# Input loads, the embedding's projection and the softplus chain moved in a two-block transformer kernel

## The chip, the core and the metric

The kernel runs on one core of a Trainium2 chip. The metric is the device time of one execution in microseconds, the median of several runs. TensorE multiplies matrices into eight PSUM banks, ScalarE and VectorE work on tiles of 128 partitions, GpSimd (POOL) and SyncE (SP) issue transfers. Each engine works through its own queue in order, and the program orders them against each other with semaphores.

## The reference, cut to what matters

The kernel computes two transformer blocks on a (256, 2048) input in fp32. The change touches the first block alone:

```
hn = rms_norm(h, g_mix_pre)
u = hn @ w_in                                  # q, k, v, xr, yg
attn = neighborhood_attention(q, k, v, rpb)
rec = rglru_bidirectional(xr, ..., lam) * gelu(yg)
    # r_gate, i_gate = sigmoid(einsum(conv(xr), w_a / w_i) + b)
    # log_a = -8 * r_gate * softplus(-lam)
mixed = concatenate([rms_norm(attn), rms_norm(rec)]) @ w_out
h = h + rms_norm(mixed, g_mix_post)
fn = rms_norm(h, g_ffn_pre)
ff = (silu(fn @ w_ffn_gate) * (fn @ w_ffn_up)) @ w_ffn_down
h = h + rms_norm(ff, g_ffn_post)
gate = sigmoid(rms_norm(h, g_ple_pre) @ w_ple_gate)
ple = p @ w_ple_proj                           # (256, 256) @ (256, 2048)
h = h + rms_norm(gate * ple, g_ple_post)
```

The second block (a modulated norm, two kinds of attention, and a layer of 16,384 experts) is not touched.

## The kernel before, in words

All weights pass through TensorE in chunks of 128 x 2048 fp32 (1 MB). A chunk is loaded by the SP queue into one of four ring slots (raw_load, L743), and a load into a slot waits until the chunk four places before has been multiplied. ScalarE rounds the chunk to a high part (upper_in, L1488), VectorE subtracts that from the chunk for a low part (lower_in, L2090), and TensorE multiplies both with the high and low part of the activations. For a stationary chunk TensorE first does the sixteen products with the high part, then the sixteen with the low part (high_pass L440, low_pass L445).

The first block's chunks are numbered: 0 to 7 are xr, then q, k, v, yg, the output projection (wout, from N_IN = 40, sixteen chunks), then 88 chunks of gate/up, then down. Outputs of successive stationary chunks go to banks 0 to 3 in turn; the transposes use banks 4 to 7.

**The start.** SP loads the first half of the projection weights, the two tiles of x, the second half of the projection weights, and then the chunks. TensorE works three panels of the embedding's projection (pproj_panel, L862; a panel is 512 columns for both halves of the tokens, and does not depend on x), turns the first four pieces of the normed x (x1_turn), works the fourth panel and goes on with chunk 0, into which the other twelve transposes are woven. ScalarE and VectorE norm half of the tokens each, copy the panels' results out of PSUM (ple_out, ple_out_v), make the high and low part of chunks 0 and 1, and of the turned x. Ahead of all this VectorE does thirteen small instructions of the softplus series on 128 x 16 (L2065 to L2072), for which ScalarE supplies an Exp (L1469).

After that comes a loop over the chunks that is the same on each engine. In step n VectorE sums chunk n - 1's output (x_sum, L2172), does the convolution of that block (conv, L2118), and then makes the low part of chunk n + 3. TensorE does the gate matmuls of block n - 2 (gates, L898) right after chunk n, for n = 2 to 9; they wait for the convolution of that block. The loop's step n is also where ScalarE makes the high part of chunk n + 3.

The projection's result is stored to DRAM by POOL (L3019), since its place in SBUF is needed, and read back after the down projection. The store is followed on the POOL queue by sixteen transfers of the attention bias.

**The norm ahead of gate/up.** After wout's last chunks, which end with the second half of the tokens, VectorE and ScalarE form mixed, its norm, the residual sum and its norm, first for one half of the tokens and then for the other; TensorE waits for the last piece (h3_normed, L991), turns the result, and weaves the other transposes into the first chunk of gate/up. The last pieces that VectorE takes from the banks (mixed_in, L2279) are the second half's last two columns. In gate/up VectorE also sums the modulation of the second block (ada), whose pieces POOL stores.

## Time and the profile before

| what | value |
|---|---|
| median of 3 runs | 3170.28 us (3170.25 to 3170.77) |
| the profiled execution, its time | 3166.81 us |
| its span, first to last instruction | 3165.1 us |
| TensorE busy | 3084.6 us, 97% of the span |
| VectorE busy | 2263.1 us, 72% |
| ScalarE busy | 1429.5 us, 45% |
| memory traffic | 754.23 MB, 238 GB/s over the span |

Start times in the profile are microseconds from the start of the span. PE is TensorE's matmuls, PEld its weight loads, DVE VectorE, ACT ScalarE. A note in brackets behind an instruction is how long its engine had stood idle before it, and which engine, tile and line released it.

### The profile page before, as it was taken

What the parts mean: (1) busy time and instruction counts of PE and PEld (TensorE: products, weight loads), DVE (VectorE), ACT (ScalarE), POOL (GpSimd) and SP (SyncE); (2) the same over time, 40 slices, a digit from 0 to 9 for tenths busy, and PEclk for the clock granted to TensorE, in tenths of its full rate; (3) what the DMA queues carried; (4) which work ended last, traced back from release to release, by engine and by line L of the source; (5) the groups of instructions that cost most, each with busy time, mean ns of one, the idle gap of its engine ahead of it and who ended that gap; (6) DMA issues with size and microseconds to landing.
All of it is one profiled execution on the core that took longest, in us unless ns stands there. A gap on an engine that the chain in (4) does not pass through costs nothing.

```text
span 3165.1 us, 43074 instructions
## 1 busy us (share of the span) xinstructions
PE 3084.6 (97%) x16124; PEld 2642.1 (83%) x16124; DVE 2263.1 (72%) x2675; ACT 1429.5 (45%) x1439; POOL 710.7 (22%) x513
## 2 busy tenths in 40 slices
PE   8999899999999998999979999999999999999997
PEld 7888788888888876888779888888888888888886
DVE  7766788888888978556788888766665555555556
ACT  5556544444444455446554444444444343443432
POOL 1100000000000000000002888888880110011100
PEclk9999999999999999999989999999999999999999
DMA  8444577777789865784435777888876667666763
GB/s 280 176 172 182 227 279 277 276 280 276 277 300 347 310 246 181 265 319 148 159 127 180 235 211 219 264 256 258 258 225 236 244 245 253 243 250 246 253 238 113
DMA packets 195358, 754.23 MB, mean 238 GB/s; under 512 B 53826, under 2 KB 53858, under 8 KB 124850
## 3 DMA queue, kind: packets, MB, share of 16 engines
q1 hardware_dynamic: 129988, 664.86, 58.0%
q0 software_dynamic: 55904, 70.92, 8.2%
q10 hardware_dynamic: 9360, 17.04, 1.4%
q8 instruction: 65, 1.06, 0.1%
q14 instruction: 41, 0.34, 0.0%
HBM read 714.82 MB, written 37.93 MB: 238 GB/s over the span
## 4 chain that ended last, share of the span: by engine, by line
PE 90%; DVE 5%; ACT 2%; issue 2%; DMA 2%; DVEq 0%; ACTq 0%; SPq 0%
PE bank L440 26%; PE bank L428 15%; PE bank L430 15%; PE bank L429 15%; PE bank L445 14%; ACT ffn_hi L1493 1%; DMA ring<-in_first 1%; PE bank L870 1%; DVE raw_lo L2094 0%; PE bank L560 0%; PE bank L907 0%; DMA ring<-in_pgate 0%; PE bank L434 0%; DMA ring<-in_wo_pq 0%; DVE raw_lo L2363 0%
## 5 line engine op out<-in xcount | busy, mean ns | idle before, releaser
L2808 DVE TENSOR_TENSOR part_lo<-ring,ffn_hi 128x2048 fp32r<-128x2048 f32 x256 | 587.0, 2293 | 329.9 <-ACT ffn_hi L1976 327.3
L440 PE MATMUL bank<-h_both,ffn_hi 128*128 128x512 f32 x3440 | 820.7, 391 | 0.2 <-ACT ffn_hi L1680 0.2
L1976 ACT ACTIVATE ffn_hi<-ring 128x2048 fp32r<-128x2048 f32 x252 | 483.5, 1919 | 619.4 <-PE bank L445 397.2
L440 PEld LDWEIGHTS bank<-h_both,ffn_hi 128*128 128x128 f32 x3440 | 633.0, 188 | 124.3 <-ACT ffn_hi L1680 0.6
L3128 POOL DMA_INDIRECT weight_dram<-misc x256 | 558.8, 2183 | 87.6 <-issue 75.2
L428 PE MATMUL bank<-ffn_hi,coef_hi 128*128 128x512 f32 x1024 | 398.4, 389 | 1.0 <-DVE coef_lo L2959 1.0
L429 PE MATMUL bank<-part_lo,coef_hi 128*128 128x512 f32 x1024 | 398.4, 389 | 0.0
L430 PE MATMUL bank<-ffn_hi,coef_lo 128*128 128x512 f32 x1024 | 398.4, 389 | 0.0
L2094 DVE TENSOR_TENSOR raw_lo<-ring,ffn_hi 128x2048 fp32r<-128x2048 f32 (+1 forms) x131 | 297.8, 2277 | 111.4 <-ACT ffn_hi L1493 110.4
L1493 ACT ACTIVATE ffn_hi<-ring 128x2048 fp32r<-128x2048 f32 x133 | 254.7, 1916 | 264.5 <-DMA ring<-in_first 99.3
L1680 ACT ACTIVATE ffn_hi<-ring 128x2048 fp32r<-128x2048 f32 x87 | 166.8, 1919 | 262.6 <-DMA ring<-in_gateup 260.5
L445 PEld LDWEIGHTS bank<-h_both,part_lo 128*128 128x128 f32 x2048 | 262.6, 191 | 10.0
L445 PE MATMUL bank<-h_both,part_lo 128*128 128x256 f32 x2048 | 265.7, 283 | 0.0
L2258 DVE SCALAR_TENSOR_TENSOR misc<-misc,cact 128x512 f32<-128x512 f32 x300 | 224.5, 748 | 15.2 <-DVE misc L2258 1.4
L428 PEld LDWEIGHTS bank<-ffn_hi,coef_hi 128*128 128x128 f32 x1024 | 192.2, 188 | 41.3 <-issue 1.4
L430 PEld LDWEIGHTS bank<-ffn_hi,coef_lo 128*128 128x128 f32 x1024 | 192.2, 188 | 40.0
L429 PEld LDWEIGHTS bank<-part_lo,coef_hi 128*128 128x128 f32 x1024 | 192.2, 188 | 39.9
L2363 DVE TENSOR_TENSOR raw_lo<-ring,ffn_hi 128x2048 fp32r<-128x2048 f32 x87 | 198.5, 2282 | 1.4 <-ACT ffn_hi L1680 1.4
L3063 POOL DMA_DIRECT2D mod_dram<-misc x20 | 9.8, 488 | 803.4 <-DVE misc L2272 803.4
L445 PEld LDWEIGHTS bank<-h_both,raw_lo 128*128 128x128 f32 x1392 | 178.4, 191 | 6.8
L3141 POOL DMA_DIRECT2D misc<-weight_dram x64 | 34.6, 540 | 662.7 <-DVE coef_lo L2959 574.1
L445 PE MATMUL bank<-h_both,raw_lo 128*128 128x256 f32 x1392 | 180.5, 283 | 0.0
(450 smaller groups left out, 4862.0 us busy)
## 6 DMA issues: line engine op xcount, KB each, us to landing
ring<-in_u_table SPq DMA_DIRECT2D x128, 1024.0 KB, 4.9
ring<-in_v_table SPq DMA_DIRECT2D x128, 1024.0 KB, 4.8
misc<-in_w_ada SPq DMA_DIRECT2D x192, 512.0 KB, 5.6
ring<-in_gateup SPq DMA_DIRECT2D x88, 1024.0 KB, 4.8
ring<-in_first SPq DMA_DIRECT2D x56, 1024.0 KB, 4.8
ring<-in_down SPq DMA_DIRECT2D x44, 1024.0 KB, 7.5
ring<-in_stream SPq DMA_DIRECT2D x40, 1024.0 KB, 4.9
ring<-in_wo_pq SPq DMA_DIRECT2D x32, 1024.0 KB, 4.8
```

Of the source, the lines that this page charges most:

```text
L428: nc.tensor.matmul(out, hi, x_hi, start=start, stop=False)
L429: nc.tensor.matmul(out, hi, x_lo, start=False, stop=False)
L430: return nc.tensor.matmul(out, lo, x_hi, start=False, stop=stop)
L440: nc.tensor.matmul(out[:, 0:2 * S], hi[:, k * P:(k + 1) * P], x_pair(k), start=k == 0, stop=False)
L445: m = nc.tensor.matmul(out[:, S:2 * S], lo[:, k * P:(k + 1) * P], x_hi[:, k, :], start=False, stop=k == KD - 1)
L1493: a.activation(ffn_hi[n % PARTS], ffn_raw[n % RAW], ACT.Copy).then_inc(sem("hi_ready"), 1)
L1976: a.activation(part_hi[j % PARTS], raw[j % RAW], ACT.Copy).then_inc(sem("hi_ready"), 1)
L2094: i = v.tensor_tensor(raw_lo[n % RAW][:, cs], ffn_raw[n % RAW][:, cs], ffn_hi[n % PARTS][:, cs].bitcast(F32), ALU.subtract)
L2258: i = v.scalar_tensor_tensor(out=acc, in0=ring_[:, s, :], scalar=cact[:, k:k + 1], in1=acc, op0=ALU.mult, op1=ALU.add)
L2363: v.tensor_tensor(raw_lo[j % RAW], ffn_raw[j % RAW], ffn_hi[j % PARTS].bitcast(F32), ALU.subtract)\
L2808: v.tensor_tensor(part_lo[j % PARTS], raw[j % RAW], part_hi[j % PARTS].bitcast(F32), ALU.subtract).then_inc(sem("lo_ready"), 1)
L3128: g_.indirect_dma_start(out=places, out_offset=bass.IndirectOffsetOnAxis(ap=gstage[:, t, k:k + 1], axis=0), in_=wstage[:, t, k:k + 1], in_ ...
```

## The change

Six edits:

1. SP loads both tiles of x first, then the first half of the projection weights (columns 0 to 1023). The second half is loaded much later, into another place, between the chunks of wout.
2. TensorE works panel 0 ahead of the transposes and panel 1 after the first four. Panels 2 and 3 (late_panel) come after wout's last chunk, ahead of the wait for the norm; they use banks 0 to 3, which the norm's pieces must have left.
3. ScalarE makes the high part of chunk 0 only ahead of the turned x, and those of chunks 1 and 2 behind it. VectorE does the low part of chunk 1 as a whole behind the turned x, then its two copies of panel 1, then the low part of chunk 2.
4. Softplus: the Exp comes behind ScalarE's chunk 2, and the thirteen small instructions behind VectorE's low part of chunk 2, ahead of the loop. Before, they stood ahead of x.
5. ScalarE copies the late panels out: one copy ahead of a root of the norm and one behind it for the second half of the tokens, two between its first chunks of gate/up. TensorE's first four chunks of gate/up wait for one of these copies each.
6. POOL stores the first half of the result where it stored all of it, and the second half behind the first piece of the modulation; VectorE waits for that store after the first eight chunks of gate/up.

```diff
@@ -180,6 +180,8 @@
         xrT = big[:, 8448:8448 + RB * XP].rearrange("p (b s) -> p b s", b=RB)
         pproj_w = big[:, 0:2 * CH].rearrange("p (j c) -> p j c", j=2)
         pproj_out = big[:, 2 * CH:4 * CH].rearrange("p (t c) -> p t c", t=T)
+        pproj_w2 = big[:, 6144:6144 + CH]
+        pproj_out2 = big[:, 8192:8192 + T * 1024].rearrange("p (t c) -> p t c", t=T)
         mixed1 = big[:, 2048:6144].rearrange("p (t c) -> p t c", t=T)
         hidT = big[:, :].rearrange("p (f s) -> p f s", f=KF)
         ple = big[:, 0:T * D].rearrange("p (t c) -> p t c", t=T)
@@ -721,10 +723,9 @@
 
         @block.sync
         def _(sp_):
-            sp_.dma_start(pproj_w[:, 0, :], io["pproj"][0]).then_inc(sem("pproj_in"), 16)
             for t in range(T):
                 sp_.dma_start(nat[:, t, :], io["x"][0, t * P:(t + 1) * P, :]).then_inc(sem("x_in"), 16)
-            sp_.dma_start(pproj_w[:, 1, :], io["pproj"][1]).then_inc(sem("pproj_in2"), 16)
+            sp_.dma_start(pproj_w[:, 0, :], io["pproj"][0]).then_inc(sem("pproj_in"), 16)
 
             def ada_load(j, g, ada_to=ada_ring):
 
@@ -762,6 +763,8 @@
             ada_early(5, 1)
             raw_load(N_IN + 12, io["first"][N_IN + 12])
             ada_early(6, 2)
+            sp_.wait_ge(multiplied, N_IN + 1)
+            sp_.dma_start(pproj_w2, io["pproj"][1]).then_inc(sem("pproj_in2"), 16)
             for n in range(N_IN + 13, N_IN + 16):
                 raw_load(n, io["first"][n])
             ada_early(8, 2)
@@ -861,30 +864,38 @@
 
             def pproj_panel(c):
 
-                pe.wait_ge(sem("pproj_in2" if c // 2 else "pproj_in"), 16)
-                if c >= 2:
-                    pe.wait_ge(sem("ple_copied" if c == 2 else "ple_copied_v"), 2)
+                pe.wait_ge(sem("pproj_in"), 16)
                 for t in range(T):
                     for k in range(2):
-                        at = (c % 2) * 2 * BAND + k * BAND
-                        m = pe.matmul(bank[(2 * c + t) % 4][:, :], pT[:, k, t * P:(t + 1) * P],
-                                      pproj_w[:, c // 2, at:at + BAND], start=k == 0, stop=k == 1)
+                        at = c * 2 * BAND + k * BAND
+                        m = pe.matmul(bank[2 * c + t][:, :], pT[:, k, t * P:(t + 1) * P],
+                                      pproj_w[:, 0, at:at + BAND], start=k == 0, stop=k == 1)
                 m.then_inc(sem("pproj_done"), 1)
+
+            def late_panel(c):
+
+                pe.wait_ge(sem("pproj_in2"), 16)
+                for t in range(T):
+                    pe.wait_ge(taken, out_no("wout", 8) + (5, 7, 6, 8)[2 * c + t])
+                    for k in range(2):
+                        at = c * 2 * BAND + k * BAND
+                        m = pe.matmul(bank[2 * c + t][:, :], pT[:, k, t * P:(t + 1) * P],
+                                      pproj_w2[:, at:at + BAND], start=k == 0, stop=k == 1)
+                    m.then_inc(sem("pproj_late"), 1)
 
             def x1_turn(k):
                 for t in range(T):
                     m = pe.transpose(bank[4 + k % 4][:, t * P:(t + 1) * P], nat[:, t, k * P:(k + 1) * P], ident[:, :])
                 m.then_inc(sem("x_turned"), 1)
 
-            for c in range(3):
-                pproj_panel(c)
+            pproj_panel(0)
             pe.wait_ge(sem("consts_in"), 16 * 2)
             pe.wait_ge(sem("ones_set"), 1)
             pe.wait_ge(sem("x_normed"), 1 + T)
             for k in range(4):
                 x1_turn(k)
-            pproj_panel(3)
-            pe.wait_ge(sem("ple_copied"), 3)
+            pproj_panel(1)
+            pe.wait_ge(sem("ple_copied"), 1)
             wait_lo(pe, 0)
             for k in range(KD):
                 ks = slice(k * P, (k + 1) * P)
@@ -915,9 +926,9 @@
 
             for n in range(1, 24):
                 if n == 1:
-                    pe.wait_ge(sem("ple_copied"), 4)
+                    pe.wait_ge(sem("ple_copied"), 2)
                 if n in (2, 3):
-                    pe.wait_ge(sem("ple_copied_v"), n + 1)
+                    pe.wait_ge(sem("ple_copied_v"), n - 1)
                 stationary_chunk(pe, ("xr", "q", "k")[n // 8], n % 8, x1_hi, x1_lo, pair=x1_pair)
                 if 2 <= n < 10:
                     gates(0, n - 2)
@@ -987,6 +998,8 @@
                     m.then_inc(sem("mixed_half"), 1)
             for n in range(N_IN + 13, N_IN + 16):
                 wout_chunk(n, (1,)).then_inc(multiplied, 1)
+            late_panel(0)
+            late_panel(1)
 
             pe.wait_ge(sem("h3_normed"), 2 * T)
 
@@ -1005,6 +1018,8 @@
                     turning = first and j == 0
                     pe.wait_ge(sem("lo_ready" if turning else "hi_ready"), SPLIT_GU + j + 1 + 8 * it)
                     wait_bank(pe, "gateup", j, it, 8)
+                    if first and j < 4:
+                        pe.wait_ge(sem("ple_late"), j + 1)
                     if not turning:
                         high_pass(out_bank("gateup", j), ffn_hi[j % PARTS], h3_pair)
                         pe.wait_ge(sem("lo_ready"), SPLIT_GU + j + 1 + 8 * it)
@@ -1463,10 +1478,6 @@
         def _(a):
             steps = Steps(a, "act_step")
             a.dma_start(pT[:, :, :], io["pT"]).then_inc(sem("pT_in"), 16)
-            a.wait_ge(sem("cols_in"), 16)
-
-            a.wait_ge(sem("softplus_in"), 1)
-            a.activation(sp[:, 1, :], sp[:, 0, :], ACT.Exp, scale=-1.0).then_inc(sem("softplus_exp"), 1)
             a.wait_ge(sem("ones_set"), 1)
             a.activation(st[:, 30:31], ones[:, 0:1], ACT.Sqrt)
 
@@ -1506,22 +1517,23 @@
 
             a.wait_ge(sem("x_in"), 16 * T)
             a.activation(resid[:, 1, :], nat[:, 1, :], ACT.Square, accum_out=st[:, 1:2]).then_inc(sem("x_normed"), 1)
-            ple_out(0)
-            ple_out(1)
             root()
             a.wait_ge(sem("root_taken"), 1)
             a.activation(nat[:, 1, :], nat[:, 1, :], ACT.Copy, scale=st[:, 17:18]).then_inc(sem("x_normed"), 1)
             upper_in(0)
-            upper_in(1)
+            ple_out(0)
+            a.wait_ge(sem("cols_in"), 16)
             x_gain = gain("g_mix_pre")
             for k in range(KD):
                 a.wait_ge(sem("x_turned"), TURN_AT["n1"] + k + 1)
                 a.activation(x1_hi[:, k, :], bank[4 + k % 4][:, 0:S], ACT.Copy, scale=x_gain(k)).then_inc(
                     sem("x_hi_out"), 1)
                 if k == 3:
-                    ple_out(4)
-            ple_out(5)
+                    ple_out(1)
+            upper_in(1)
             upper_in(2)
+            a.wait_ge(sem("softplus_in"), 1)
+            a.activation(sp[:, 1, :], sp[:, 0, :], ACT.Exp, scale=-1.0).then_inc(sem("softplus_exp"), 1)
 
             recA, recB = nat[:, 0, :], nat[:, 1, :]
             recU, recH = aux[:, 0, :], aux[:, 1, :]
@@ -1661,10 +1673,20 @@
                                          accum_out=ssq[:, t, c:c + 1])
                         i.then_inc(sem("ssq_in"), 1)
 
+            def ple_late(n):
+
+                a.wait_ge(sem("pproj_late"), n + 1)
+                a.activation(pproj_out2[:, n % 2, n // 2 * BAND:(n // 2 + 1) * BAND], bank[n][:, :], ACT.Copy).then_inc(
+                    sem("ple_late"), 1)
+
             for t in range(T):
                 mixed_squares(4 + 2 * t, t, 2)
                 mixed_squares(5 + 2 * t, t, 3)
+                if t == 1:
+                    ple_late(0)
                 root(t, 2 + t, 1)
+                if t == 1:
+                    ple_late(1)
                 resid_squares(0, (t,))
                 root(t, 2 + t, 1)
                 a.wait_ge(sem("root_taken"), 2 + t)
@@ -1707,6 +1729,8 @@
 
             for j in range(1, PARTS):
                 ffn_upper(j)
+                if j < 3:
+                    ple_late(j + 1)
             with loop(a, KF // 4 - 1) as it:
                 gated(it, 8)
             gated(KF // 4 - 1, 4)
@@ -2061,6 +2085,43 @@
             lam = cols[:, COLS["lam"]:COLS["lam"] + 2 * RB]
             link(v.tensor_scalar(sp[:, 0, :], lam, -1.0, None, ALU.mult))
             v.tensor_tensor(sp[:, 0, :], sp[:, 0, :], lam, ALU.max).then_inc(sem("softplus_in"), 1)
+            v.wait_ge(sem("x_in"), 16 * T)
+            link(v.tensor_tensor_reduce(resid[:, 0, :], nat[:, 0, :], nat[:, 0, :], 1.0, 0.0, ALU.mult, ALU.add, st[:, 0:1]))
+            v.wait_ge(sem("x_normed"), 1)
+            roots(D, EPS)
+            v.memset(mxs[:, 0, 0:1], 0.0).then_inc(sem("root_taken"), 1)
+            v.tensor_scalar(nat[:, 0, :], nat[:, 0, :], st[:, 16:17], None, ALU.mult).then_inc(sem("x_normed"), 1)
+
...
+            v.wait_ge(sem("x_normed"), 1 + T)
+
...
+            lower_in(0)
+            x_gain = gain("g_mix_pre")
+            for k in range(KD):
+                v.wait_ge(sem("x_hi_out"), TURN_AT["n1"] + k + 1)
+                v.scalar_tensor_tensor(out=x1_lo[:, k, :], in0=bank[4 + k % 4][:, 0:S], scalar=x_gain(k),
+                                       in1=x1_hi[:, k, :].bitcast(F32), op0=ALU.mult, op1=ALU.subtract).then_inc(
+                    sem("x_lo_out"), 1)
+            lower_in(1)
+            ple_out_v(2)
+            ple_out_v(3)
+            lower_in(2)
             v.wait_ge(sem("softplus_exp"), 1)
             link(v.tensor_scalar(sp[:, 2, :], sp[:, 1, :], 2.0, None, ALU.add))
             link(v.reciprocal(sp[:, 2, :], sp[:, 2, :]))
@@ -2070,47 +2131,6 @@
             for m in (13, 11, 9, 7):
                 link(v.tensor_tensor(sp[:, 3, :], sp[:, 3, :], sp[:, 2, :], ALU.mult))
                 link(v.tensor_scalar(sp[:, 3, :], sp[:, 3, :], 1.0 / m, None, ALU.add))
...
-            ple_out_v(2)
-            ple_out_v(3)
-            v.wait_ge(sem("x_normed"), 1 + T)
-
...
-            lower_in(0)
-            lower_in(1, 0)
-            x_gain = gain("g_mix_pre")
-            for k in range(KD):
-                v.wait_ge(sem("x_hi_out"), TURN_AT["n1"] + k + 1)
-                v.scalar_tensor_tensor(out=x1_lo[:, k, :], in0=bank[4 + k % 4][:, 0:S], scalar=x_gain(k),
-                                       in1=x1_hi[:, k, :].bitcast(F32), op0=ALU.mult, op1=ALU.subtract).then_inc(
-                    sem("x_lo_out"), 1)
-                if k == 7:
-                    lower_in(1, 1)
-            lower_in(2)
-            ple_out_v(6)
-            ple_out_v(7)
 
             cw = lambda j, b: cols[:, COLS["conv_w"] + j * RB + b:COLS["conv_w"] + j * RB + b + 1]
             v.wait_ge(sem("xr_padded"), 1)
@@ -2393,6 +2413,7 @@
             ffn_lower(1)
             ffn_lower(2)
             gateup_round(0, first=True)
+            v.wait_ge(sem("ple_stored"), 32)
             with steps.loop(KF // 4 - 2, 4) as it:
                 gateup_round(it + 1)
             gateup_round(KF // 4 - 1, last=True)
@@ -2488,7 +2509,7 @@
             v.memset(mxs[:, 0, 0:1], 0.0).then_inc(sem("root_taken"), 1)
             ada_end(ADA_FFN - 1)
 
-            v.wait_ge(sem("ple_stored"), 32)
+            v.wait_ge(sem("ple_stored"), 48)
 
             def gated_piece(c, t):
                 s = slice(c * BAND, (c + 1) * BAND)
@@ -3014,9 +3035,10 @@
             g_.dma_start(rope_t[:, :, :], io["rope"]).then_inc(sem("consts_in"), 16)
             g_.wait_ge(sem("x_normed"), 1 + T)
             g_.dma_start(rg_w.rearrange("p z g b c -> p (z g b c)"), io["rg"]).then_inc(sem("rg_in"), 16)
-            g_.wait_ge(sem("ple_copied"), 4)
-            g_.wait_ge(sem("ple_copied_v"), 4)
-            g_.dma_start(ple_dram, pproj_out.rearrange("p t c -> p (t c)")).then_inc(sem("ple_stored"), 16)
+            g_.wait_ge(sem("ple_copied"), 2)
+            g_.wait_ge(sem("ple_copied_v"), 2)
+            ple_rows = ple_dram.rearrange("p (t c) -> p t c", t=T)
+            g_.dma_start(ple_rows[:, :, 0:1024], pproj_out[:, :, 0:1024]).then_inc(sem("ple_stored"), 16)
 
             rp = io["rpb"]
             NR, NCC = 2 * WIN_R - 1, 2 * WIN_C - 1
@@ -3063,6 +3085,8 @@
                 g_.dma_start(flat[:, at], mod_row[0:1, :]).then_inc(sem("mod_out"), 16)
 
             mod_piece(0)
+            g_.wait_ge(sem("ple_late"), 4)
+            g_.dma_start(ple_rows[:, :, 1024:2048], pproj_out2).then_inc(sem("ple_stored"), 16)
             with loop(g_, ADA_DOWN + 1) as it:
                 mod_piece(it + 1)
             row_in(aux[:, 1, :], "g_ffn_post", sem("row_in"))
@@ -3070,6 +3094,7 @@
             with loop(g_, ADA_FFN - ADA_DOWN - 3) as it:
                 mod_piece(it + ADA_DOWN + 2)
             g_.wait_ge(sem("hid_ready"), 2 * HID_Q)
+            g_.wait_ge(sem("ple_stored"), 32)
             g_.dma_start(ple.rearrange("p t c -> p (t c)"), ple_dram).then_inc(sem("ple_stored"), 16)
             g_.wait_ge(sem("mod_out"), 16 * (ADA_FFN - 1))
             mod_piece(ADA_FFN - 1)
```

## Rows read from the trace of the kernel before

**Rows 1.** The page's head: the span and the number of instructions.
```profile
span 3165.1 us, 43074 instructions
```
**Rows 2.** Waits, TensorE: engine, line, releaser; us in total, times, longest.
```profile
PE bank L995 <- ACT nat L1671: 10.9, 1, 10.9
```
**Rows 3.** Loads of x on the SP queue: issues and time to landing.
```profile
L726 SPq DMA_DIRECT2D nat<-in_x x2: 422/423/424, 1.4 to 1.9; - x2
...
DMA to landing us min/median/max: 8.3/9.3/10.3
```
**Rows 4.** Timeline, 0 to 25 us: start, us, engine, line, operation.
```profile
6.91 12.93 PE L870 MATMUL bank<-big,pT 128*128 128x512 f32 x24 [6.91 <-DMA pT<-in_pT]
...
9.38 0.17 DVE L2065 TENSOR_SCALAR sp<-sp 128x16 f32<-128x16 f32 x1 [1.63 <-ACT sp L1469]
...
11.96 0.17 DVE L2072 TENSOR_SCALAR sp<-sp 128x16 f32<-128x16 f32 x1
...
12.38 0.19 PEld L870 LDWEIGHTS bank<-big,pT 128*128 128x128 f32 x1 [0.24 <-issue]
...
15.70 2.00 ACT L1513 ACTIVATE nat<-nat,st 128x2048 f32<-128x2048 f32 x1 [0.36 <-DVE mxs L2077]
...
18.82 0.19 PEld L870 LDWEIGHTS bank<-big,pT 128*128 128x128 f32 x1 [0.24 <-issue]
...
24.12 0.47 PE L434 MATMUL bank<-x_both,ffn_hi 128*128 128x512 f32 x1
```
**Rows 5.** Timeline, 28 to 58 us.
```profile
28.69 0.20 PEld L876 LDWEIGHTS bank<-ident,nat 128*128 128x128 f32 x2 [0.29 <-DVE x_both L2106]
...
31.24 0.59 ACT L1504 ACTIVATE big<-bank 128x512 f32<-128x512 f32 x1
...
32.43 3.85 PE L440 MATMUL bank<-x_both,ffn_hi 128*128 128x512 f32 x16
33.67 2.29 DVE L2094 TENSOR_TENSOR raw_lo<-ring,ffn_hi 128x2048 fp32r<-128x2048 f32 x1 [1.81 <-ACT ffn_hi L1493]
...
41.50 0.48 DVE L2126 SCALAR_TENSOR_TENSOR big<-big,cols,conv_tmp 128x256 f32<-128x256 f32 x1
...
43.60 1.03 PE L907 MATMUL bank<-big,misc 128*128 128x256 f32 x4
...
49.45 0.48 DVE L2126 SCALAR_TENSOR_TENSOR big<-big,cols,conv_tmp 128x256 f32<-128x256 f32 x1
...
50.04 1.08 PE L907 MATMUL bank<-big,misc 128*128 128x256 f32 x4
...
50.73 1.92 ACT L1493 ACTIVATE ffn_hi<-ring 128x2048 fp32r<-128x2048 f32 x1 [11.40 <-DMA ring<-in_first]
...
57.70 1.13 PE L907 MATMUL bank<-big,misc 128*128 128x256 f32 x4 [1.02 <-DVE big L2126]
```
**Rows 6.** Windows: stretch, length, busy per engine, granted clock, DMA share, GB/s.
```profile
60.00:80.00 20.00, 20.00 (x112) 17.56 (x112) 17.53 (x23) 10.55 (x12) 0.00 (x0) 1.00 0.81 216
```
**Rows 7.** Timeline of the norm ahead of gate/up and its first chunks.
```profile
374.31 0.74 DVE L2288 SCALAR_TENSOR_TENSOR big<-bank,st,big 128x512 f32<-128x512 f32 x1
...
377.27 0.20 ACT L1479 ACTIVATE st<-st 128x1 f32<-128x1 f32 x1 [0.56 <-DVE st L2298]
...
383.84 2.53 PE L995 MATMUL bank<-ident,nat 128*128 128x128 f32 x10 [10.88 <-ACT nat L1671]
...
395.47 3.92 PE L440 MATMUL bank<-h_both,ffn_hi 128*128 128x512 f32 x16 [0.17 <-ACT ffn_hi L1680]
```
**Rows 8.** Windows and one timeline row: granted clock (third from the end) around pauses.
```profile
376.80:377.00 0.20, 0.00 (x0) 0.00 (x0) 0.19 (x2) 0.00 (x0) 0.00 (x0) 0.83 1.16 492
...
387.10:387.20 0.10, 0.10 (x3) 0.10 (x1) 0.10 (x1) 0.00 (x0) 0.00 (x0) 0.64 0.00 0
...
1240.00:1241.00 1.00, 0.00 (x0) 0.00 (x0) 1.00 (x1) 1.00 (x1) 0.00 (x0) 0.75 1.01 426
...
1247.83 1.97 PE L1118 MATMUL bank<-ident,nat 128*128 128x128 f32 x8 [12.42 <-ACT nat L1800]
```

## The forecast

> **What bounds the kernel now.** I read the page first [rows 1]: TensorE works 97% of the span, so only a stretch in which it stands still, or runs at the lower clock, can give or lose time. The table of waits names the largest of these near the edit, 10.9 us in the norm ahead of gate/up [rows 2]; the start is the other. I went through the first 60 us instruction by instruction [rows 4, 5]. TensorE starts at 6.91, works through three panels of the embedding's projection until 19.84 (24 matmul instructions), then four transposes, the last panel, and starts chunk 0 at 24.12. The normalised input was complete at 17.70 (15.70 plus 2.00), and TensorE was not free for it until two microseconds later. From chunk 0 on it is nearly seamless: the stops are 0.29 at 28.69 (the first half of a split that VectorE put in between) and 1.0 at 57.70, where the gate matmuls of the recurrence (L907) wait for VectorE's convolution. From 60 on TensorE is full [rows 6], so a shift at 60 reaches the norm at 373 unchanged, and there the norm's last inputs come from TensorE.
>
> The working is done on the profiled execution (span 3165.1, own time 3166.81). The three timed runs have a median of 3170.28, 3.47 more; differences are added to that median.
>
> **Part 1, the loads.** The 1 MB loads land one behind another: the two x tiles, second and third in the queue, at 9.75 and 12.2 (first and last issue at 1.4 and 1.9, landing 8.3 and 10.3 later) [rows 3], so 2.5 apart. With x first it is in at 9.75, the panel weights take the third place at 12.2, and chunk 0, fourth, lands near 14.7. The norm took 5.5 from the landing to 17.70 [rows 3, 4], so it is done near 15.2. That is 2.5 earlier, but it is not what TensorE waits for next: panel 0 stands ahead of the transposes and begins only at 12.2. The reads of cols move behind x on ScalarE and cost nothing, since chunk 0's split and x cover them.
>
> **Part 2, panels 0 and 1.** Each panel is eight instructions. The pace of rows 4 at 12.38 and 18.82 is 15 steps in 6.44, so 0.43 each. The last 16 of the first 24 take 6.88, which leaves 12.93 - 6.88 = 6.05 for the first eight, although the clock column reads full there; I go by the pace. Now: 12.25 + 6.05 = 18.3 for panel 0, then 4.28 for four transposes and a panel, as from 19.84 to 24.12 now: chunk 0 at 22.6. The same by differences: the start moves 5.35 back, 16 instructions of 6.88 vanish, so -1.5. How long TensorE stays slow after a pause has other rows: 3.3 us after the norm's gap (383.84 to 387.14) [rows 7, 8]. With that the panel ends 0.9 earlier. I keep 6.05, the row of the same instructions, and -2.4 as the other end. The copies out of PSUM fall from four pairs to two, beside work.
>
> **Part 3, the order inside chunk 0.** The piece of a split that VectorE did at its middle is gone, and with it the 0.29: chunk 0 ends 1.8 earlier, at 30.5. But chunk 1's upper half is no longer made ahead. ScalarE makes it after its sixteen copies of x, which end at 31.24 before [rows 5], now 29.4; plus 1.92 is 31.35. TensorE stops 0.8. This order already stands in gate/up: chunk 1 starts at 395.47 with ScalarE's split named as its releaser, although another pair of matmuls stands ahead of it [rows 7]. Chunk 1 starts at 31.4 against 32.43: of the 1.8, 1.0 is left.
>
> **Part 4, VectorE behind it.** This is the term that decides. Before, VectorE went from the lower half of chunk 2 at 33.67 without a stop to the first convolution, done at 41.98 (41.50 plus 0.48): 8.31 for two copies, two splits, one sum and the convolution [rows 5]. Now it starts at 31.45 and has two more things in that stretch. One is the whole lower half of chunk 1 (2.2, start to start). The other is thirteen small instructions of softplus, 9.38 to 12.17 in the old place where nothing else waited: 2.79 [rows 4]. So 31.45 + 2.2 + 2.8 + 8.3 = 44.75. ScalarE's Exp and its table load, for which VectorE waited 1.63 in the old place, now have from 33.3, the end of the second split, to VectorE's arrival at 37, and cost nothing; without that cover they would cost up to 1.63. TensorE needs this convolution for gates 0 after chunk 2, at 31.45 + (43.60 - 32.43) = 42.6. It waits 2.2; before it had 1.6 to spare. Everything behind on TensorE's queue waits with it, chunk 3 first. The next convolution comes 7.95 later (41.98 to 49.93), at 52.7; TensorE arrives at 44.8 + 6.44 (43.60 to 50.04) = 51.25 and waits 1.5. Gates 1 run 2.7 later than at 50.04. Then relief: before, VectorE had to wait for chunk 5, whose load landed at 50.73, and so TensorE stood still for 1.0 ahead of gates 2. Now VectorE is at 52.7 already when it wants that chunk, its third convolution is done 5 later, near 57.7 (from landing to gates 6.97, less ScalarE's 1.92), and TensorE arrives after that, at 52.75 + 6.64 = 59.4 (50.04 to 56.68, where its wait of 1.02 began). That is 1.7 later than 57.70, and this shift remains. Bounds: if the slow start is short, +0.8; if the two copies or the small chain run one microsecond longer than in the rows, +2.7.
>
> **Part 5, panels 2 and 3 in the norm.** After the last chunk TensorE has 10.9 us of nothing [rows 2, 7]. Sixteen instructions at 0.43 are 6.9. Their weights are asked for ahead of three weight chunks that come before the norm, and those have three chunks of lead; the banks come free by the norm's own steps, the last at 375.05 (374.31 plus 0.74), before the third pair is through. So 4.0 of the gap remains and the transposes wait for the norm as before: nothing lost. If they ran at half pace, 13.7 would overrun the gap by 2.8. ScalarE's first late copy, 0.59 by the row of such a copy at 31.24 [rows 5], goes ahead of a root for which ScalarE waits 0.56 now [rows 7]; the second lies in the wait for VectorE that follows; the last two lie between splits that have a chunk of lead. I take 0; 0.6 if the first does not fit.
>
> The clock is the other side. It fell to 0.5, the lower level of 1.2 GHz, some 4.0 us after TensorE's last work at 372.96, and rose at 387.14 [rows 8]. The 3.3 us at the lower level cost at most half, 1.65; in a part of them TensorE waits for ScalarE's and VectorE's first copies, which the level does not touch, so I estimate 0.9. With panels the idle is 4.0, right where the fall came; after another stage it came 5.1 after the last work at 1235.4 [rows 8]. I take about half, -0.4, with 0 and -0.9 as ends. On this the Trainium skill (TensorE: Matmul & The Clock Gate, Loop structure matters more than you think) holds that matmuls which wait beside an idle stretch lose the full clock, while a VectorE step between matmuls does not break it; by that rule the remaining pause still loses it, and the sum would be +1.7 and not +1.3. The rows do not decide it.
>
> **Part 6, the later queues.** The first store is 1 MB instead of 2. The second goes behind the first modulation piece on the POOL queue, which needs chunk 1 of gate/up. VectorE waits for it after chunk 7; at about 5.6 a chunk (two from 32.43 to 43.60) that is some 30 us of cover, and the next piece on POOL has as long. The added wait costs nothing unless the store takes that time.
>
> **Sum:** -1.5 start, -0.3 stop, +0.8 chunk 1, +2.2 and +1.5 convolutions, -1.0 old stop: +1.7. Then -0.4 clock, 0 for copies: +1.3. That is 3168.1 for the profiled execution and 3171.6 on the median, 0.04% longer.
>
> **Rivals.**
> *The gain comes through.* If VectorE were ready for both gates, chunk 1's -1.0 stays, the old stop of 1.0 goes, and the clock holds for 0.9: -2.9, 3167.4. The early landing of x speaks for it, the sum of VectorE's rows against it: it must lose 2.2 us. 0.22.
> *The start stays slow longer.* Slow through panel 0 and the transposes to 7.4 us after its start, the end of panel 1 comes 1.2 later: +2.5, 3172.8. 0.12.
> *Transfers take the place of the wait.* Gates of block m need the convolution that stands behind the split of chunk m + 3, 6.97 after it lands (50.73 to 57.70) [rows 5]. Chunk 7's load leaves when chunk 3 is done, 51.25 now, and TensorE needs gates 4 two chunks of 6.44 after 59.4, at 72.3. Over 14.1 us of transfer each microsecond is one of time; chunk 5 took 12.5 (it left after chunk 1, at 38.2). The 2 MB of gate weights, asked for near 15 instead of 18, and the bias transfers press; the halved store relieves. At 19.1 it ends 6.3 slower, 3176.6. 0.06, half of it that far.
> *The late panels do not fit.* At half pace throughout, they hold the transposes 2.8: +4.5, 3174.8. Against it, the clock was full for 4.0 us after the last work. 0.04.
>
> **How the numbers follow.** The likeliest has 0.56, its own range 3169.8 to 3173. The range has to take in the first two rivals: 3167.0 to 3174.5 leaves about 1.5 in 10 out. A measurement of this kernel tells about 0.2%, 6.3 us, from no change. No case reaches that far down; 0.02 for what I overlooked. Slower by that much is half of the transfers' chance and a little: 0.04. Within: 0.94.
>
> **What would show it.** TensorE's first matmul near 12.2 and chunk 0 near 22.6; chunk 1 with a wait for ScalarE of about 0.8; L907 with waits for VectorE near 44.8 and 52.7, none at gates 2; a shift of about 1.7 at 60 and at the last chunk before the norm; 16 panel instructions inside the gap. The prediction is wrong if no wait stands ahead of L907, if x or chunk 0 lands after 15, or if the gap grows.

## The result: 5.85 us slower, and the profile after

The changed kernel takes 3175.34 us in the median of 19 runs (3171.96 to 3179.22); the kernel before, in 19 runs beside it, 3169.49. The ratio is 1.0018, with a 95% interval of 1.0011 to 1.0024: slower by some 5.85 us (0.18%), inside the bound for no change, but above the forecast's 3171.6 and its upper end of 3174.5. The profiled execution has a span of 3172.8 (own time 3174.51).

The largest rows of the table of TensorE's waits up to 400 us, changed kernel (engine, line, releaser; us in total, times, longest):

```profile
PE bank L871 <- DMA big<-in_pproj: 12.7, 1, 12.7
PE bank L1008 <- ACT nat L1693: 3.9, 1, 3.9
PE bank L918 <- DVE big L2146: 3.1, 1, 3.1
PE bank L430 <- DVE raw_lo L2107: 1.9, 2, 1.5
```

The norm's 10.9 us [rows 2] has become 3.9, near the 4.0 forecast. Two waits are new that the forecast has in another size or not at all: 3.1 ahead of L918 (the gate matmuls, L907 before) and 1.9 ahead of wout's L430.

The start, in the timelines of TensorE, VectorE, ScalarE and POOL of the changed kernel, which answer to [rows 4, 5] (start, length, engine, line, operation, in brackets the idle time before it and its releaser):

```profile
22.47 0.48 PE L436 MATMUL bank<-x_both,ffn_hi 128*128 128x512 f32 x1
...
31.46 3.91 PE L442 MATMUL bank<-x_both,ffn_hi 128*128 128x512 f32 x16 [0.69 <-ACT ffn_hi L1504]
...
36.01 10.74 POOL L3050 DMA_DIRECT2D misc<-in_rpb  x16
36.96 0.17 DVE L2126 TENSOR_SCALAR sp<-sp 128x16 f32<-128x16 f32 x1
...
38.20 0.18 DVE L2132 TENSOR_TENSOR sp<-sp 128x16 f32<-128x16 f32 x1
38.42 0.41 DVE L2133 TENSOR_SCALAR sp<-sp 128x16 f32<-128x16 f32 x1
...
40.84 2.29 DVE L2107 TENSOR_TENSOR raw_lo<-ring,ffn_hi 128x2048 fp32r<-128x2048 f32 x1
...
45.30 0.48 DVE L2146 SCALAR_TENSOR_TENSOR big<-big,cols,conv_tmp 128x256 f32<-128x256 f32 x1
...
45.93 1.10 PE L918 MATMUL bank<-big,misc 128*128 128x256 f32 x4 [3.08 <-DVE big L2146]
46.68 5.59 PE L442 MATMUL bank<-x_both,ffn_hi 128*128 128x512 f32 x16
...
51.83 1.92 ACT L1504 ACTIVATE ffn_hi<-ring 128x2048 fp32r<-128x2048 f32 x1 [13.57 <-DMA ring<-in_first]
...
53.85 2.29 DVE L2107 TENSOR_TENSOR raw_lo<-ring,ffn_hi 128x2048 fp32r<-128x2048 f32 x1 [0.63 <-ACT ffn_hi L1504]
...
60.46 1.03 PE L918 MATMUL bank<-big,misc 128*128 128x256 f32 x4
```

Up to chunk 1 the forecast holds: chunk 0 at 22.47 (22.6), chunk 1 at 31.46 (31.4). Then softplus takes VectorE 3.88 us (36.96 to 40.84) where the old place took 2.79 [rows 4], gates 0 run at 45.93 after a wait of 3.08, and the first sixteen matmuls of chunk 3 take 5.59. The windows of the same stretch show the clock in it (stretch, length, busy time and count of PE, PEld, DVE, ACT, POOL, then granted clock, DMA share, GB/s):

```profile
46.00:47.00 1.00, 1.00 (x5) 0.90 (x6) 0.83 (x5) 0.00 (x0) 0.75 (x2) 1.00 1.29 215
...
48.00:49.00 1.00, 1.00 (x4) 0.81 (x3) 0.93 (x4) 0.00 (x0) 0.00 (x0) 0.50 0.99 258
...
50.00:51.00 1.00, 1.00 (x5) 0.73 (x5) 1.00 (x2) 0.00 (x0) 0.00 (x0) 0.76 1.03 301
```

About 1 us after the pause of 3.08 the granted clock falls to 0.50 (1.2 GHz), although TensorE is at work again, and comes back near 50.5. Gates 2 run at 60.46 without a wait, 2.76 later than in [rows 5].

The second new loss lies at 338 to 367. Here are the late projection load, chunk 53's split with what follows it on ScalarE and VectorE, and TensorE's two waits for raw_lo, from timelines of the changed kernel:

```profile
338.79 0.52 SPq L767 DMA_DIRECT2D big<-in_pproj  x1
...
342.86 0.34 SPq L748 DMA_DIRECT2D ring<-in_first  x1
...
351.39 1.92 ACT L1504 ACTIVATE ffn_hi<-ring 128x2048 fp32r<-128x2048 f32 x1 [5.75 <-DMA ring<-in_first]
...
353.22 0.61 ACT L1510 ACTIVATE ada_hi<-misc 128x512 fp32r<-128x512 f32 x1
...
353.86 0.69 DVE L2286 TENSOR_TENSOR ada_lo<-misc,ada_hi 128x512 fp32r<-128x512 f32 x1 [3.25 <-ACT ada_hi L1510]
...
357.25 4.49 DVE L2107 TENSOR_TENSOR raw_lo<-ring,ffn_hi 128x2048 fp32r<-128x2048 f32 x2
...
359.59 0.50 PE L430 MATMUL bank<-ffn_hi,rec_hi 128*128 128x512 f32 x1 [0.45 <-DVE raw_lo L2107]
...
366.78 0.50 PE L430 MATMUL bank<-ffn_hi,rec_hi 128*128 128x512 f32 x1 [1.45 <-DVE raw_lo L2107]
```

The same steps, without the late load and the waits, in the timelines of the kernel before, which the forecast did not look at:

```profile
340.32 0.34 SPq L747 DMA_DIRECT2D ring<-in_first  x1
...
346.33 1.92 ACT L1493 ACTIVATE ffn_hi<-ring 128x2048 fp32r<-128x2048 f32 x1 [3.25 <-DMA ring<-in_first]
...
348.16 0.61 ACT L1499 ACTIVATE ada_hi<-misc 128x512 fp32r<-128x512 f32 x1
...
348.81 0.69 DVE L2266 TENSOR_TENSOR ada_lo<-misc,ada_hi 128x512 fp32r<-128x512 f32 x1 [0.76 <-ACT ada_hi L1499]
...
352.20 4.49 DVE L2094 TENSOR_TENSOR raw_lo<-ring,ffn_hi 128x2048 fp32r<-128x2048 f32 x2
```

From its issue chunk 53 took 6.0 us before and 8.5 now, behind the added 1 MB. ScalarE's rounding of a modulation piece (ada_hi) stands behind this split, VectorE's ada_lo and a piece of the norm behind the rounding, and the lower halves of chunks 53 and 54 behind these. They start 5.05 later, 2.3 more than the 2.76 that TensorE brought along, and TensorE's last matmul of wout starts 5.00 later (377.57 against 372.57), 2.2 more.

In the norm itself the changed kernel's timeline of TensorE and its windows answer to [rows 7, 8]:

```profile
377.80 7.03 PE L882 MATMUL bank<-big,pT 128*128 128x512 f32 x16
...
388.76 2.53 PE L1008 MATMUL bank<-ident,nat 128*128 128x128 f32 x10 [3.94 <-ACT nat L1693]
```
```profile
388.00:389.00 1.00, 0.24 (x1) 0.24 (x2) 0.19 (x1) 0.71 (x1) 0.00 (x0) 0.70 0.00 0
389.00:390.00 1.00, 1.00 (x6) 1.00 (x6) 0.00 (x1) 0.51 (x2) 0.00 (x0) 0.50 0.00 0
```

The sixteen late matmuls take 7.03 (6.9 forecast), the rest of the gap is 3.94 (4.0), and the clock falls in this rest, just before the transposes start.

### The profile page after: what moved, and what is told of

The parts are those of the page before. It is cut to its first block, busy times and chain, and to the rows that moved or that the text cites. A ratio compares the mean times of both kernels' runs of the same rounds, so it can differ in the third digit from the quotient of the medians.

```text
span 3172.8 us, 43075 instructions
## 1 busy us (share of the span) xinstructions
PE 3088.6 (97%) x16124; PEld 2644.1 (83%) x16124; DVE 2263.4 (71%) x2672; ACT 1428.0 (45%) x1441; POOL 715.9 (23%) x514
## 4 chain that ended last, share of the span: by engine, by line
PE 77%; DVE 4%; DMA 2%; issue 2%; ACT 1%; DVEq 0%; SPq 0%; ACTq 0%
PE bank L442 23%; PE bank L430 13%; PE bank L432 13%; PE bank L431 13%; PE bank L447 12%; DMA ring<-in_down 1%; DVE misc L2278 1%; DMA ring<-in_pgate 0%; PE bank L562 0%; DMA ring<-in_wo_pq 0%; DVE raw_lo L2383 0%; PE bank L1221 0%; DVE ada_lo L2286 0%; PE bank L982 0%; PE bank L1219 0%
## 5 line engine op out<-in xcount | busy, mean ns | idle before, releaser
L430 PE MATMUL bank<-ffn_hi,coef_hi 128*128 128x512 f32 x1024 | 398.5, 389 | 1.0 <-DVE coef_lo L2980 1.0
L430 PEld LDWEIGHTS bank<-ffn_hi,coef_hi 128*128 128x128 f32 x1024 | 192.2, 188 | 41.3 <-issue 1.4
```

Of the source, the lines that this page charges most:

```text
L430: nc.tensor.matmul(out, hi, x_hi, start=start, stop=False)
```

## The experiments

Two checkpoints serve all of them: the start of gates 2 (57.70 before) and of chunk 1 of gate/up (395.47), which is behind the norm; both are starts of rows in TensorE's timeline of each run, so of one execution. Beside them is the difference of the medians against the kernel before on the same chip (10 or 11 runs each, the changed kernel 19) with the interval of the ratio.

| run | gates 2 | chunk 1 of gate/up | median, us | ratio, 95% |
|---|---|---|---|---|
| changed kernel | +2.8 | +4.8 | +5.85 | 1.0011 to 1.0024 |
| load_behind | +3.8 | +4.4 | +3.3 | 1.0001 to 1.0019 |
| extra_load (on before) | +0.6 | +4.7 | +3.5 | 1.0000 to 1.0018 |
| softplus_ahead | +1.5 | +5.1 | +2.7 | 0.9998 to 1.0016 |
| both_undone | +0.4 | +0.9 | +1.0 | 0.9992 to 1.0010 |
| softplus_late (on before) | +2.4 | +3.0 | +3.3 | 1.0000 to 1.0018 |
| bias_later | +0.9 | +3.8 | +3.8 | 1.0002 to 1.0020 |
| bias_on_sync | +2.8 | +6.9 | +7.2 | 1.0014 to 1.0032 |
| before_bias_later (on before) | -0.2 | +0.6 | -0.4 | 0.9985 to 1.0003 |
| fill_gap | +3.6 | +4.9 | +2.9 | 1.0004 to 1.0022 |
| best_bias_early | -0.4 | +1.6 | +1.3 | 0.9991 to 1.0009 |
| best | -3.4 | -4.3 | -4.45 | 0.9976 to 0.9994 |

The last checkpoint and the median agree within 1.2 us in ten of the runs, within 2.4 in the other two (softplus_ahead, fill_gap). The intervals reach some 2.9 us to either side of a difference (2.1 for the changed kernel), more than most of what is looked for here; so the verdicts below rest on rows. The norm scatters by itself: from wout's last matmul to chunk 1 of gate/up it is 22.68 to 24.00 in six runs with late panels and no filling, 22.90 to 23.85 in the four of the old order, the kernel before among them. The start scatters too: load_behind and fill_gap leave it as in the changed kernel, but there the small chain takes 4.53 and 4.54, gates 0 wait 3.72 and 3.75, and gates 2 stand at +3.8 and +3.6. And from chunk 1 of gate/up to the last matmul the twelve other traces take 0.3 to 4.7 longer than that of the kernel before, which is the quickest there (the changed kernel 3.0); where it is much, most of it lies between 980 and 1275 us, in the down projection and the norm behind it. One trace of a run does not tell whether the change has a part in this.

**The load (load_behind, extra_load).** Theory: the late 1 MB load, ahead of chunks 53 to 55, costs the 2.2 us near 360. Rival: the loss comes with the shift from the start.

```diff
-            sp_.wait_ge(multiplied, N_IN + 1)
-            sp_.dma_start(pproj_w2, io["pproj"][1]).then_inc(sem("pproj_in2"), 16)
             for n in range(N_IN + 13, N_IN + 16):
                 raw_load(n, io["first"][n])
+            sp_.dma_start(pproj_w2, io["pproj"][1]).then_inc(sem("pproj_in2"), 16)
```

And extra_load, in the kernel before, at the place of the lines removed above:

```diff
+            sp_.wait_ge(multiplied, N_IN + 1)
+            sp_.dma_start(big[:, 6144:6144 + CH], io["pproj"][1]).then_inc(sem("ple_extra"), 16)
             for n in range(N_IN + 13, N_IN + 16):
```

> The changed kernel with the late load of the projection weights asked for behind the last three wout chunks and not ahead of them. Theory of the load: the 1 MB ahead of chunk 53 makes that chunk land 2.5 us late, ScalarE's rounding of the modulation sum stands behind its split, VectorE behind that, and TensorE loses 2.4 us near 356 to 367. Then both waits for the low part there go, the shift against the kernel before at TensorE's last matmul of wout falls from 5.0 to 2.7, and the median falls by 2.4 us (to +3.4 on the kernel before). Rival, the head alone made the loss and the waits near 360 only absorb it: the shift at the end of wout stays 5.0.

> The kernel before with nothing but the 1 MB load added at the same place of the SP queue (its data are not used; VectorE waits for it long after). Theory of the load: +2.4 us, with waits of TensorE for the low part near 353 to 362 and VectorE waiting some 3 us for the rounded modulation sum. Rival: chunks have their lead, nothing moves.

With the load behind the chunks the wait for raw_lo is gone from the table of waits, and the shift, +3.8 at gates 2, is still +3.4 at wout's last matmul, where the changed kernel went from +2.8 to +5.0. (The 2.5 between the two medians are within their noise.) The load alone, in the kernel before (into a place that nothing reads), brings the wait there: two of 2.6 together (released by L2096, its raw_lo). The rival is out. Between the checkpoints that run loses 4.1; 1 of it lies in the norm's scatter.

**Softplus (softplus_ahead, both_undone, softplus_late).** The edits put ScalarE's Exp and VectorE's thirteen instructions back ahead of x, alone and together with the load; and move them behind chunk 2 in the kernel before.

```diff
+            a.wait_ge(sem("softplus_in"), 1)
+            a.activation(sp[:, 1, :], sp[:, 0, :], ACT.Exp, scale=-1.0).then_inc(sem("softplus_exp"), 1)
             a.wait_ge(sem("ones_set"), 1)
...
+            v.wait_ge(sem("softplus_exp"), 1)
+            link(v.tensor_scalar(sp[:, 2, :], sp[:, 1, :], 2.0, None, ALU.add))
...
             v.wait_ge(sem("x_in"), 16 * T)
```

> The changed kernel with softplus back ahead of x on both engines. Theory of the chain: VectorE gets its 3.9 us back, the gate matmuls at 45.9 start near 42.8 without a wait, the clock does not fall behind it, and the shift at 60 goes from +2.7 to about -1. Rival, the transfers: chunk 5 still lands near 51.8, so the gates of block 2 cannot start before 58.5, and the shift at 60 is about +0.9. Theory of the load: the loss of 2.4 near 360 stays either way.

> Load behind the chunks and softplus ahead of x, together. If the two causes add, the shift at the end of wout is that of the second run less 2.4: about +0.9 by the transfers, -1 by the chain alone; the median is within 1.5 us of the kernel before. If they hide each other, it is lower than that sum.

> The kernel before with one part of the change alone: softplus (ScalarE's Exp, VectorE's thirteen small instructions) behind the lower half of chunk 2; loads, projection and all else as before. Chain theory: VectorE had 1.6 us to spare at gates 0 (convolution done at 41.98, TensorE there at 43.60); a chain of 2.8 leaves a wait of about 1.2 at L907, a chain of 3.9 one of 2.3, with no wait for it at gates 1 and none or a small one at gates 2 (before 1.0), so +0.2 to +1.3 at 60 us. If a pause of TensorE brings the lower clock as it did in the changed kernel, a pause of 2.3 adds up to 1.5 in chunk 3. Rival (the order of the projection, not softplus, makes VectorE late): no wait ahead of L907 at gates 0, 0 or less at 60. Medians: 0 to +2 us, no step at 356 to 367 us.

In softplus_ahead gates 0 wait for nothing, but gates 1 and 2 wait 2.4 together, and only 1.2 is won at gates 2, nearer to the rival's +0.9 than to the chain's -1. What holds gates 2 is chunk 5, split at 52.25: VectorE waits 3.26 for it. In softplus_late, gates 0 wait 1.65 and gates 1 another 1.17; the chain alone costs 2.4 at gates 2, more than the +0.2 to +1.3 expected, since gates 1 wait too. So the projection's new order is not what makes VectorE late. With both parts undone 4.8 of the 5.85 are gone by the medians, and 3.9 of the 4.8 at chunk 1 of gate/up.

**The bias transfers (bias_later, bias_on_sync, before_bias_later).** Why did thirteen instructions take 3.88 us? POOL issues its sixteen bias transfers from 36.01 to 46.75 beside them. One edit holds these until chunk 4 is multiplied; one has SyncE issue them, behind chunk 5's load; one makes the first edit in the kernel before.

```diff
             rp = io["rpb"]
+            g_.wait_ge(multiplied, 5)
```

And in bias_on_sync, behind the load with n == 5 on the SP queue:

```diff
-                    g_.dma_start(bias1[GRID_W * half:GRID_W * (half + 1), h], src).then_inc(sem("bias_in"), 16)
+                            sp_.dma_start(bias1[GRID_W * half:GRID_W * (half + 1), h], src).then_inc(sem("bias_in"), 16)
```

> The changed kernel, in which POOL's sixteen bias transfers wait until chunk 4 is multiplied. Port or issue theory (VectorE's small instructions take 0.30 to 0.42 instead of 0.17 because POOL issues transfers beside them): the softplus chain takes 2.8 instead of 3.9 us, the wait ahead of gates 0 falls from 3.1 to about 2.0, and if the shorter pause keeps the full clock, chunk 3 takes 4.0 per sixteen matmuls instead of 5.6: about 1.1 to 2.5 less at 60 us. Transfers theory: chunks 5 and 6 land about 2 us sooner (14.7 and 14.5 from their issue), which alone moves nothing at TensorE. Rival (the chain is slow for another reason): chain 3.9, wait 3.1, shift at 60 as before. Nothing changes near 356 to 367 us. Against the kernel before: +3 to +5 us.

> The changed kernel, in which the sixteen bias transfers are issued by SyncE behind chunk 5's load instead of by POOL; POOL issues nothing beside VectorE, but the bytes still move between 37 and 50 us. Issue theory (VectorE's small instructions are slow only beside POOL's issuing): the softplus chain takes 2.8 as in bias_later. Traffic theory (the many small packets slow them): single instructions of 0.30 to 0.42 again and a chain of 3.3 to 3.9. In the time of the kernel this is worth about 1 us at gates 0; SyncE's issuing may hold chunk 6's load back, which would show at gates 3. Against the kernel before: +3 to +6 us.

> The kernel before with one edit: the sixteen bias transfers wait until chunk 4 is multiplied. If the gain of the best version over the kernel before comes from the bias transfers alone: the stop of 1.0 ahead of gates 2 goes (chunk 5 lands about 2 us sooner than 50.73), -1 us at 60, and the rest as before: -0.5 to -1.5 by medians. If the gain needs the new order of loads and panels as well, nothing more than that 1.0 shows, against -3.5 at 58 us in the best version.

From the timelines of bias_later:

```profile
37.01 0.17 DVE L2126 TENSOR_SCALAR sp<-sp 128x16 f32<-128x16 f32 x1
...
39.80 2.29 DVE L2107 TENSOR_TENSOR raw_lo<-ring,ffn_hi 128x2048 fp32r<-128x2048 f32 x1
...
43.62 1.91 ACT L1504 ACTIVATE ffn_hi<-ring 128x2048 fp32r<-128x2048 f32 x1 [5.30 <-DMA ring<-in_first]
...
44.85 1.10 PE L918 MATMUL bank<-big,misc 128*128 128x256 f32 x4 [1.94 <-DVE big L2146]
45.60 4.00 PE L442 MATMUL bank<-x_both,ffn_hi 128*128 128x512 f32 x16
```

The chain takes 2.79, the forecast's number; gates 0 run at 44.85 (44.8 in the forecast) and the clock holds: 4.00 for sixteen matmuls. That is worth 1.9 at gates 2. And chunk 5 lands at 43.62 instead of 51.83. From the timelines of bias_on_sync:

```profile
38.80 12.96 SPq L760 DMA_DIRECT2D misc<-in_rpb  x16
...
45.92 2.05 PE L927 MATMUL bank<-big,misc 128*128 128x256 f32 x4 [1.96 <-DVE big L2155]
...
46.85 0.17 DVE L2213 TENSOR_SCALAR sp<-sp 128x16 f32<-128x16 f32 x1
...
47.40 4.89 PE L442 MATMUL bank<-x_both,ffn_hi 128*128 128x512 f32 x16
...
61.65 1.92 ACT L1513 ACTIVATE ffn_hi<-ring 128x2048 fp32r<-128x2048 f32 x1 [12.74 <-DMA ring<-in_first]
```

The chain takes 2.80 here, and the wait ahead of gates 0 falls to 1.96; that gates 0 run no earlier comes from this execution's start, in which chunk 1 stood at 32.57 instead of 31.46. The transfers move mostly behind it, 2660 packets under 512 B from 44 to 48, so the fair test is the next twelve small instructions, 45.80 to 48.28: all at 0.17 or 0.18 amid these packets. In the changed kernel only 17 such packets moved while softplus ran (36 to 41), and the small instructions are back at 0.17 from 46.99 on, when POOL has issued its last. POOL's issuing slows them, not the traffic. Only TENSOR_SCALAR is slowed (0.41 against 0.17), and not each one (0.17 at 36.96); TENSOR_TENSOR beside it stays at 0.18. The Trainium skill (SBUF — State Buffer, Who interferes with whom) says that tensor_scalar can enter a two-port mode, which contends with GpSimd for the port pair that the two share, and that tensor_tensor contends only with GpSimd's reads. The trace agrees as to which of the two is slowed; that it is this port, no run shows.

The kernel before already had the row. There POOL issues the same transfers beside the small instructions that follow its first convolution:

```profile
38.26 10.62 POOL L3028 DMA_DIRECT2D misc<-in_rpb  x16
...
43.19 0.42 DVE L2184 TENSOR_SCALAR sp<-sp 128x16 f32<-128x16 f32 x1
```

In before_bias_later, where POOL issues nothing beside them, all twelve of these take 0.17 or 0.18.

In bias_on_sync the price falls on the next load: chunk 6 leaves only at 51.80, behind sixteen issues that take SyncE 12.96, and lands 9.85 later, at 61.65. Gates 3 wait 1.5 for it, so this is the slowest run, above the +3 to +6 expected. In the kernel before, holding the transfers removes the stop of 1.0 at gates 2 [rows 5], but that execution's transposes started 1.0 late; the median is -0.4, no change that can be told.

**The gap (fill_gap).** The last late panel multiplies its pair three times, so that TensorE has work through most of the remaining 3.94.

```diff
-                    for k in range(2):
+                    for k in (0, 1) * (3 if c and t else 1):
```

> The changed kernel, in which the last of the late panels multiplies its pair three times over (the first two results are overwritten by the third), so that TensorE works about 1.7 us longer inside the norm's gap. Clock theory (the clock fell because 3.9 us without work were left): the pause becomes 2.2, the granted clock stays at 1.0 through the transposes and the first matmuls of gate/up, and the first chunk of gate/up starts to end 0.9 us sooner by the estimate of the prediction, up to 1.65. Rival (something else ends the full clock there): 0.5 in the same stretch and no gain; or the added matmuls delay the transposes. By medians 0 to -1.6 against the changed kernel, near the limit of what the medians tell; the windows of the trace decide.

TensorE's timeline and windows of this run:

```profile
378.77 10.46 PE L882 MATMUL bank<-big,pT 128*128 128x512 f32 x24
...
389.74 0.44 PE L1008 MATMUL bank<-ident,nat 128*128 128x128 f32 x2 [0.51 <-ACT nat L1693]
```
```profile
389.00:390.00 1.00, 0.49 (x3) 0.26 (x3) 0.17 (x1) 0.69 (x1) 0.00 (x0) 1.00 0.00 0
```

The added matmuls took 3.4, twice what was expected of them; 0.51 of the pause is left. The clock stays at 1.00 across it, and from wout's last matmul (starting at 378.55; 377.57 in the changed kernel) to chunk 1 of gate/up it is 21.84 instead of 22.68: 0.84, close to the 0.9 of the forecast. (The medians put this run 2.95 ahead of the changed kernel, within their noise and more than these rows explain.) The other two filled runs, best and best_bias_early, have 21.89 and 21.85, below all runs without.

**All together (best, best_bias_early).** The changed kernel with the load behind, softplus ahead of x, the gap filled, chunk 1's upper half ahead of the copies of x (its lower half in two pieces); best also holds the bias transfers.

```diff
             upper_in(0)
+            upper_in(1)
...
             lower_in(0)
+            lower_in(1, 0)
...
+                if k == 7:
+                    lower_in(1, 1)
```

> The changed kernel with the late load behind chunks 53 to 55, softplus back ahead of x, chunk 1's upper half made ahead of the copies of x and its lower half in two pieces, the bias transfers after chunk 4, and the last late panel's pair three times over. If the causes named so far are all: chunk 0 at 22.5, chunk 1 without a wait, no or little wait at gates 0 and 1, at 60 us -0.5 to -1.8 against the kernel before, no step near 360, full clock across the norm's gap (-0.9): -1 to -3 us against the kernel before, the fastest of all. Rival (the transfers of chunks 5 and 6 hold gates 2 and 3 whatever VectorE does): at 60 us +1 or more, and the kernel is not faster than before.

> The best version with the bias transfers where the changed kernel has them. Softplus stands ahead of x and chunk 1's lower half is in two pieces, so VectorE has no long chain beside POOL; chunk 5 lands about 2 us later. Theory that the transfers alone then hold gates 2: a wait of 1 to 2 us for VectorE's convolution ahead of gates 2 at 58 and -1.5 to -2.5 at 60 against the kernel before. Rival (with VectorE early the transfers do not matter): no wait and -3.5 at 60. Medians: -2 to -4.5 against the kernel before.

From timelines and windows of best_bias_early:

```profile
50.29 1.92 ACT L1505 ACTIVATE ffn_hi<-ring 128x2048 fp32r<-128x2048 f32 x1 [12.66 <-DMA ring<-in_first]
...
57.27 2.07 PE L917 MATMUL bank<-big,misc 128*128 128x256 f32 x4 [2.76 <-DVE big L2147]
...
58.78 6.10 PE L442 MATMUL bank<-x_both,ffn_hi 128*128 128x512 f32 x16
```
```profile
59.00:60.00 1.00, 1.00 (x4) 0.71 (x4) 1.00 (x2) 0.00 (x0) 0.00 (x0) 0.50 0.88 186
```

TensorE comes to gates 2 at 54.51 (57.27 less the wait of 2.76), 2.2 ahead of the kernel before (57.70 less 1.02), but chunk 5 lands at 50.29, as it did at 50.73 in [rows 5]. The lead becomes a wait, and with the wait comes the lower clock: the four gate matmuls take 2.07 instead of 1.13 and the next sixteen 6.10 instead of 4.02 in the kernel before. Its median is +1.3, where -2 to -4.5 was expected. With the transfers held, best has its table of waits from 20 to 400 us nearly empty:

```profile
PE bank L430 <- issue: 1.0, 1, 1.0
PE bank L1007 <- DVE h_both L715: 0.5, 1, 0.5
PE bank L1007 <- ACT nat L1692: 0.5, 1, 0.5
PE bank L562 <- ACT misc L667: 0.2, 1, 0.2
```

It is 4.45 us faster than the kernel before (0.9976 to 0.9994), more than expected, and -4.3 stands already at chunk 1 of gate/up. Against the changed kernel that is about 10 us (5.85 + 4.45). In the profiled executions this lead is gone at the end (spans 3165.4 and 3165.1), all of it in the later stretch, in which other traces lose up to 4.2 as well; that the kernel is faster rests on the medians and on the rows up to chunk 1 of gate/up.

## Why the prediction was wrong

It had the direction and one of two places right and the size wrong: +1.3 forecast, +5.85 measured, of which 4.8 stand at chunk 1 of gate/up. The 3.5 up to there that the forecast lacks are 1.1 in part 4, 2.2 in part 5 and 0.2 in the clock. The interval of the ratio reaches from 3.5 to 7.6 us, so the 4.8 can be all of it; whether a part of the change lies in the later stretch is open.

- **Parts 1 to 3 (-1.5, -0.3, +0.8): right, in part by luck.** Chunk 0 and chunk 1 came within 0.13. But the first matmul came 0.45 late (12.70 against 12.25), and panel 0 took 5.32 up to the transposes (12.70 to 18.02) where 6.05 was taken; the two misses cancel.
- **Part 4 (+1.7 at gates 2, measured +2.8): the mechanism was right, the terms of the small chain and of the second wait mis-sized.** The row that priced it, 2.79, was taken where nothing stood beside; the new place is beside POOL's issuing, where it takes 3.88 (4.53 and 4.54 in two further traces), and the kernel before showed such a slowed TENSOR_SCALAR at 43.19, inside the stretch that the forecast went through. The bound of "one microsecond longer" held this trace, at its end. The second effect was not in the sum at all: with the wait of 3.1 came the lower clock, and chunk 3's 1.6 took the place of the second wait, forecast at 1.5: VectorE's second convolution was done at 53.22, and TensorE came to gates 1 only at 54.02. bias_later, without POOL beside, gives the forecast's 44.8, but +0.9 instead of +1.7, for the second wait was too large as well: gates 1 wait 0.55 there, since the second convolution follows the first after 7.30 (44.70 to 52.00) and not after 7.95, which was a row beside POOL's issuing.
- **Part 5 (0, measured +2.2; wout's last matmul starts at 377.57 against 372.57): the step that failed.** "Their weights are asked for ahead of three weight chunks that come before the norm, and those have three chunks of lead". The lead is TensorE's; I looked for no one else who waits. ScalarE and VectorE work through a queue in which chunk 53's split stands ahead of the modulation and a piece of the norm, so a late chunk delays all of these, and then TensorE. load_behind, without the late chunk, has no such wait, and extra_load has it in the kernel before.
- **Clock (-0.4, measured -0.2, inside the norm's scatter).** I took half of 0.9 where the rows did not decide. The rule of the Trainium skill that the forecast weighed (TensorE: Matmul & The Clock Gate, Loop structure matters more than you think) holds that matmuls behind a long idle wait lose the full clock; by that rule the remaining pause gives nothing, and the trace agrees: 0.50 at 389. Filled to 0.5, the gap gives the 0.84.
- **Copies, late panels, store: right at 0.** No wait for them shows.
- **The rivals.** The transfers were not the bound in the changed kernel: VectorE waited 0.63 for chunk 5 (53.85), its third convolution was done at 58.75, and TensorE came to gates 2 later still, at 60.46. But chunk 5 landed 14.5 us after its issue (37.32 to 51.83), and once VectorE was early, that rival's mechanism took the whole lead, two chunks ahead of the place I gave it. In these runs the gain comes through only with the transfers held.

## What to carry to other kernels

Price a moved chain by what will run beside it in its new place, not by its row in the old one. Before putting a load ahead of others, follow each delayed one through every queue that handles it: an engine with slack may share a queue with work that has none. A start won ahead of a wait for a transfer is lost again at that wait, and a longer wait can cost the clock as well; move the transfer first.

## What the runs showed that was not expected

- The sixteen bias transfers, 96 KB each, cost a 1 MB weight load beside them 8 us: chunk 5 lands at 51.83 with them and at 43.62 without.
- The length of a pause alone does not tell whether the clock falls: after 1.94 it stayed (bias_later, 4.00 for sixteen matmuls), after 1.96 it fell (bias_on_sync, 4.89).
